# Keys transposed by VectorE and a trip through memory, x fetched by quarters on ScalarE's queue, squares of x added by GpSimd

## The diff under test

VectorE multiplies the keys in place and transposes them within 32 x 32 blocks (`kend_sq`). SyncE stores them with four DMAs (32 features each) into a buffer in device memory in which the blocks change places, and loads them back as `kend_tok`; TensorE's transposes and ScalarE's copies out of PSUM are gone. The loads of x of the blocks from 2 on move from SyncE's to ScalarE's queue, two quarters at the first value tile of the block before, two behind the splits of the first two quarters. The additions of the squares move from VectorE (one operation of 128x768) to GpSimd (two of 128x384); VectorE keeps the last sum. The last state step no longer comes earlier than its turn: what is still behind is flushed ahead of `state_in`.

```diff
@@ -213,7 +213,7 @@
             out.append((kind, b, h))
             if kind in BEHIND:
                 left, kind = BEHIND[kind]
-                lag.append((0 if (b, h) == (OWN - 1, B_HEADS - 1) else left, kind, b, h))
+                lag.append((left, kind, b, h))
 
     out += [("v", 0, 0), ("v_out", 0, 0), ("v", 0, 1), ("v_out", 0, 1)] + prep(1)[0] + [("v", 0, 2), ("v_out", 0, 2)]
     for h, nxt in enumerate(prep(1)[1:]):
...
@@ -239,6 +239,8 @@
             nxt = nxt[1:]
             if b == 1 and n < AHEAD:
                 out.append(("w_split", n, 0))
+    while lag:
+        flush()
     out.append(("state_in", 0, 0))
 
 
...
@@ -259,7 +261,7 @@
 
 
 
-BEHIND = {"gates": (1, "key_t"), "key_t": (0, "state")}
+BEHIND = {"gates": (0, "kend_back"), "kend_back": (1, "state")}
 
 STEPS = steps()
 ACCUMULATOR = 7
...
@@ -515,18 +517,16 @@
         first = P * KT * sum(n for _, n in SUPER[:b]) + P * 2 * n * q
         return x_t[first:first + P * 2 * n].rearrange("(p k c) -> p k c", k=2, c=n)
 
+    kend_rows = [nc.dram_tensor(f"kend_rows{i}", (FULL, P), F32, kind="Internal").ap() for i in range(2)]
+
     block = ctx.enter_context(nc.Block())
 
     @block.sync
     def _(sp):
         def load_x(b, *quarters):
-            c, n = SUPER[b]
-            if b >= 2:
-
-                wait_full(sp, ("f", b - 2, B_HEADS - 1))
             for q in quarters or range(4):
                 k = slice(2 * q, 2 * q + 2)
-                sp.dma_start(x_raw[b % 2][:, k, 0:n], x_of(b, q)).then_inc(x_landed[b % 2][q], 16)
+                sp.dma_start(x_raw[b][:, k, 0:SUPER[b][1]], x_of(b, q)).then_inc(x_landed[b][q], 16)
 
         def load_resident(p):
             if p < PIECES:
...
@@ -541,6 +541,25 @@
 
                 wait_full(sp, last_use(u - RING))
             sp.dma_start(w_raw[u % RING][:], w[u]).then_inc(w_landed[u % RING], 16)
+
+        def store_kend(no):
+
+            n, i = SUPER[no // B_HEADS][1], no % 2
+            sp.wait_ge(kend_squared, no + 1)
+            if no >= 2:
+                sp.wait_ge(kend_back[i], 16 * (no // 2))
+            for g in range(0, P, 32):
+                sp.dma_start(kend_rows[i][0:n, g:g + 32].rearrange("(m a) b -> a m b", a=32),
+                             kend_sq[i][g:g + 32, 0:n].rearrange("a (m b) -> a m b", b=32)).then_inc(kend_stored[i], 16)
+
+        def load_kend(no):
+
+            n, i = SUPER[no // B_HEADS][1], no % 2
+            sp.wait_ge(kend_stored[i], 16 * 4 * (no // 2 + 1))
+            if no >= 2:
+                sp.wait_ge(state_added, no - 1)
+            sp.dma_start(kend_tok[i][:, 0:n // P, :],
+                         kend_rows[i][0:n].rearrange("(t p) d -> p t d", p=P)).then_inc(kend_back[i], 16)
 
         n = SUPER[0][1]
         x_first = x_t[0:P * n].rearrange("(p c) -> p c", c=n)
...
@@ -562,9 +581,11 @@
             sp.dma_start(t[:], a).then_inc(consts_in, 16)
         for u in range(RING):
             load_block(u)
-        for b in range(2, OWN + 1):
-            load_x(b)
-
+        for kind, a, s in STEPS:
+            if kind == "gates":
+                store_kend(B_HEADS * a + s)
+            elif kind == "kend_back":
+                load_kend(B_HEADS * a + s)
         wait_full(sp, ("f", OWN - 1, B_HEADS - 1))
         for q in range(4):
             sp.dma_start(res[:, 2 * q:2 * q + 2, :], x_of(OWN, q)[:, :, OWN_COLS]).then_inc(residual_in, 16)
...
@@ -593,8 +614,23 @@
         pool.memset(start_f[:], 0.0).then_inc(scan_ready, 1)
         pool.memset(weigh[:, :, 0:FULL], 0.0).then_inc(scan_ready, 1)
         pool.memset(weigh[:, :, FULL:FULL + 1], 1.0).then_inc(scan_ready, 1)
+        def add_squares(b, q):
+
+            pool.wait_ge(x_squared, 4 * b + q + 1)
+            if b * 3 + q > 1:
+                pool.wait_ge(x_added, 3 * b + q - 1)
+            for k in range(2):
+                v = x_acc[:, k, 0:SUPER[b][1]]
+                ins = pool.tensor_tensor(v, v, x_sq[(q - 1) % 2][:, k, 0:SUPER[b][1]], ALU.add)
+            ins.then_inc(x_added, 1)
+
         for kind, a, s in STEPS:
-            if kind == "w_res" and a >= RESIDENT - POOL_HEADS:
+            if kind == "x_square":
+                for q in range(1, 4):
+                    add_squares(a, q)
+            elif kind == "x_low" and s:
+                add_squares(a, s)
+            elif kind == "w_res" and a >= RESIDENT - POOL_HEADS:
                 hi, lo, r = resident(a)
                 wait_resident_high(pool, a)
                 for q in range(4):
...
@@ -633,6 +669,12 @@
                 act.wait_ge(x_added, 3 * b + 1)
             dst = x_sq[(q - 1) % 2] if q else x_acc
             act.activation(dst[:, :, 0:n], x_raw[b % 2][:, 2 * q:2 * q + 2, 0:n], ACT.Square).then_inc(x_squared, 1)
+
+        def load_x(b, *quarters):
+
+            for q in quarters:
+                k = slice(2 * q, 2 * q + 2)
+                act.dma_start(x_raw[b % 2][:, k, 0:SUPER[b][1]], x_of(b, q)).then_inc(x_landed[b % 2][q], 16)
 
         for step in STEPS:
             kind, a, s = step
...
@@ -671,6 +713,8 @@
                                          scale=gain[:, kt:kt + 1])
                 ins.then_inc(x_high, 1)
                 square(a, s)
+                if a >= 2 and s < 2:
+                    load_x(a, s + 2)
             elif kind == "w_res" and not high_on_dve(a):
                 hi, _, r = resident(a)
                 act.wait_ge(res_landed[a], 16)
...
@@ -682,6 +726,10 @@
             elif kind == "v_out":
                 step = ("v", a, s)
                 b, n = PLACE[step][0], SUPER[a][1]
+                if 1 <= a < OWN and s == 0:
+
+                    wait_full(act, ("f", a - 1, B_HEADS - 1))
+                    load_x(a + 1, *(range(4) if a + 1 == OWN else (0, 1)))
                 wait_full(act, step)
                 if a >= 2 and s == 0:
 
...
@@ -703,13 +751,6 @@
                 else:
                     act.wait_ge(f_scaled, B_HEADS * a + s + 1)
                     act.activation(f[s % 2][:, 0:n], f[s % 2][:, 0:n], ACT.Sigmoid).then_inc(f_made, 1)
-            elif kind == "key_t":
-                b, tiles = PLACE[step][0], SUPER[a][1] // P
-                wait_full(act, step)
-                if B_HEADS * a + s >= 2:
-                    act.wait_ge(state_added, B_HEADS * a + s - 1)
-                act.activation(kend_tok[s % 2][:, 0:tiles, :], pb[b][:, 0:P * tiles].rearrange(
-                    "p (i d) -> p i d", d=P), ACT.Copy).then_inc(read[b], 1)
             elif kind == "evac":
                 step = ("proj", a, 0)
                 b, n = PLACE[step][0], a[:2]
...
@@ -842,14 +883,10 @@
             ins.then_inc(links["sem"], 1)
             dve.wait_ge(links["sem"], links["n"])
 
-        def add_squares(b, q):
-            if q == 0:
-                return
+        def sum_squares(b, q):
             v = x_acc[:, :, 0:SUPER[b][1]]
-            dve.wait_ge(x_squared, 4 * b + q + 1)
-            dve.tensor_tensor(v, v, x_sq[(q - 1) % 2][:, :, 0:SUPER[b][1]], ALU.add).then_inc(x_added, 1)
-            dve.wait_ge(x_added, 3 * b + q)
             if q == 3:
+                dve.wait_ge(x_added, 3 * b + 3)
                 parts = acc_parts[:, :, 0:SUPER[b][1]]
                 link(dve.tensor_tensor(v[:, 0], v[:, 0], v[:, 1], ALU.add))
                 link(dve.tensor_copy(parts[:, 1], v[:, 0]))
...
@@ -966,9 +1002,11 @@
                                        weigh[:, s, FULL:(first - 1 if first else None):-1],
                                        0.0, ALU.mult, ALU.add).then_inc(f_used, 1)
                 dve.wait_ge(f_used, no + 1)
+                dve.tensor_tensor(keyb[:, 0:n], keyb[:, 0:n], after[:, 1:n + 1], ALU.mult).then_inc(kend_made, 1)
+                dve.wait_ge(kend_made, no + 1)
                 if no >= 2:
-                    wait_full(dve, ("key_t", *divmod(no - 2, B_HEADS)))
-                dve.tensor_tensor(kend[s % 2][:, 0:n], keyb[:, 0:n], after[:, 1:n + 1], ALU.mult).then_inc(kend_made, 1)
+                    dve.wait_ge(kend_stored[no % 2], 16 * 4 * (no // 2))
+                dve.transpose(kend_sq[s % 2][:, 0:n], keyb[:, 0:n]).then_inc(kend_squared, 1)
                 link(dve.tensor_copy(weigh[:, s, FULL:FULL + 1], after[:, 0:1]))
             elif kind == "state_in":
                 dve.wait_ge(consts_in, 16 * 7)
...
@@ -1273,18 +1311,9 @@
                     ins = three_pass(pb[bs[0]][:, 0:t.stop - t.start], wf_hi[:, s, k, :], wf_lo[:, s, k, :],
                                      x_hi[a % 2][:, k, t], x_lo[a % 2][:, k, t], k == 0, k == KT - 1)
                 ins.then_inc(full[bs[0]], 1)
-            elif kind == "key_t":
-
-                if a == 0 and s == 0:
-                    pe.wait_ge(ident_in, 16)
-                pe.wait_ge(kend_made, B_HEADS * a + s + 1)
-                wait_free(pe, step)
-                for i, (t0, _) in enumerate(tiles_of(SUPER[a][1])):
-                    ins = pe.transpose(pb[bs[0]][:, i * P:(i + 1) * P], kend[s % 2][:, t0:t0 + P], ident[:])
```

(18 more changed lines are left out.)

## The computation

```python
def rms_norm(x, g):                                    # x: 2048 prompt and 64 sample tokens of 1024
    y = x * rsqrt(mean(x * x, axis=-1) + EPS)
    return y * g
f = lb + (1 - lb) * sigmoid(x_norm @ w_f)              # forget gates, 4 heads of 128
v = x_norm @ w_i                                       # values, 4 heads of 128
k = 1 - f
# chunk by chunk:
k_end = k * exp(last - cumsum(log f))                  # the key, with what is forgotten after it
S_new = exp(last) * S + einsum('bshd,bshv->bhdv', k_end, v)
```

## The kernel as it stood

| | |
|---|---|
| three timed runs | 407.67, 426.82, 426.69 us |
| profiled execution: its own time, its span | 407.91 us, 406.1 us |
| spans of the 8 cores, granted clock | 405.1 to 406.1 us, 0.993 to 0.998 |
| busy share PE, PEld, DVE, ACT, POOL | 97%, 91%, 65%, 47%, 35% |
| 50 to 200 us: PE idle | none |
| PE waits up to 200 us | 1.9 end_one, 1.2 wi_hi, 0.7 acc_parts, 0.3 x_lo, 0.2 wi_lo |
| POOL busy, 50 to 200 us | 8.0 us between 50 and 80, 1.5 us between 165 and 200 |
| POOL addition 128x256 (L609), x164 | 826 ns mean, 1,031 ns for the 8 up to 200 us |
| DVE addition of squares 128x768 (L850) | 951 ns median |
| DMA share of the 16 engines, 50 to 80, 80 to 110, 110 to 140 us | 2%, 15%, 18% |
| x_raw load, 384 KB, x19: issue to landing | 6.6 us |
| stores of 64 KB, state_first and state_last | 4.2 and 4.0 us |

### One profiled run, no edit

One profiled execution on the slowest core, in us unless ns is written; L12 is line 12 of the kernel. 1 busy time (PEld: TensorE's weight loads), 2 busy tenths in 40 slices (PEclk: granted clock), 3 DMA queues, 4 the chain that ended last, 5 costly groups with the idle time before them and its releaser, 6 DMA issues.

```text
span 406.1 us, 6893 instructions; the slowest of 8 cores (405.1 to 406.1 us)
## 1 busy us (share of the span) xinstructions
PE 393.3 (97%) x2675; PEld 368.3 (91%) x2675; DVE 262.2 (65%) x493; ACT 192.6 (47%) x344; POOL 140.5 (35%) x183
## 2 busy tenths in 40 slices
PE   7899999999999999999999999999999999989994
PEld 6699789988998998998999999989899999989993
DVE  4888996775296499795166678559752163588333
ACT  6747476143524825421243326365553464545551
POOL 2023034000000000000037620475658579599870
PEclk9999999999999999999999999999999999999998
DMA  7995500040013040004133422435324344445402
GB/s 202 338 304 192 154 3 2 0 103 2 0 43 115 2 131 26 0 2 107 46 106 129 125 92 96 146 127 166 107 73 150 117 153 159 155 157 193 170 2 107
DMA packets 17759, 43.68 MB, mean 108 GB/s; under 512 B 2880, under 2 KB 7232, under 8 KB 17728
## 3 DMA queue, kind: packets, MB, share of 16 engines
q1 hardware_dynamic: 15856, 42.46, 32.8%
q10 hardware_dynamic: 1872, 0.80, 0.7%
HBM read 41.38 MB, written 1.87 MB: 106 GB/s over the span
## 4 chain that ended last, share of the span: by engine, by line
PE 87%; DVE 6%; DMA 2%; issue 2%; ACT 1%; SPq 1%; DVEq 0%; ACTq 0%
PE bank L1185 74%; PE bank L1294 3%; DMA wi_raw<-in_w_i 2%; PE bank L1283 1%; DVE x_lo L927 1%; PE bank L1395 1%; PE bank L1252 1%; PE bank L1191 1%; PE bank L1366 1%; DVE x_acc L850 1%; PE bank L1391 1%; PE bank L1380 1%; PE bank L1331 1%; PE bank L1220 1%; PE bank L1341 1%
## 5 line engine op out<-in xcount | busy, mean ns | idle before, releaser
L609 POOL TENSOR_TENSOR w_lo<-w_raw,w_hi 128x256 fp32r<-128x256 f32 x164 | 130.0, 826 | 111.2 <-ACT w_hi L681 111.0
L1185 PE MATMUL bank<-x_hi,w_hi 128*128 128x264 f32 (+1 forms) x272 | 79.8, 293 | 0.0
L1185 PE MATMUL bank<-x_lo,w_hi 128*128 128x264 f32 (+1 forms) x272 | 77.6, 285 | 0.0
L1185 PE MATMUL bank<-x_hi,w_lo 128*128 128x264 f32 (+1 forms) x272 | 77.5, 285 | 0.0
L1185 PE MATMUL bank<-x_hi,wf_hi 128*128 128x384 f32 (+2 forms) x192 | 62.6, 326 | 0.0
L1185 PE MATMUL bank<-x_hi,wf_lo 128*128 128x384 f32 (+2 forms) x192 | 61.7, 321 | 0.0
L1185 PE MATMUL bank<-x_lo,wf_hi 128*128 128x384 f32 (+2 forms) x192 | 61.7, 321 | 0.0
L681 ACT ACTIVATE w_hi<-w_raw 128x1024 fp32r<-128x1024 f32 x50 | 52.5, 1053 | 6.9 <-PE bank L1185 6.9
L1185 PEld LDWEIGHTS bank<-x_hi,w_hi 128*128 128x128 f32 x272 | 51.0, 188 | 1.0 <-issue 0.2
L1185 PEld LDWEIGHTS bank<-x_lo,w_hi 128*128 128x128 f32 x272 | 51.1, 188 | 0.0
L1185 PEld LDWEIGHTS bank<-x_hi,w_lo 128*128 128x128 f32 x272 | 51.0, 188 | 0.0
(11 more groups left out here) (213 smaller groups left out, 753.2 us busy)
## 6 DMA issues: line engine op xcount, KB each, us to landing
w_raw<-in_w SPq DMA_DIRECT2D x50, 512.0 KB, 3.9
x_raw<-in_x_t SPq DMA_DIRECT2D x19, 384.0 KB, 6.6
wf_raw<-in_w_f SPq DMA_DIRECT2D x4, 512.0 KB, 13.0
wi_raw<-in_w_i SPq DMA_DIRECT2D x3, 512.0 KB, 10.4
res<-in_x_t SPq DMA_DIRECT2D x4, 264.0 KB, 5.1
x_raw<-in_x_t SPq DMA_DIRECT2D x4, 256.0 KB, 4.7
out_y<-res SPq DMA_DIRECT2D x2, 396.0 KB, 2.9
wi_raw<-in_w_i SPq DMA_DIRECT2D x2, 256.0 KB, 4.2
```

The source lines that it names most:

```text
L609: ins = pool.tensor_tensor(w_lo[i][:, k], w_raw[i][:, k], w_hi[i][:, k].bitcast(F32), ALU.subtract)
L1185: ins = pe.matmul(out, *pairs[n], start=first and n == 0, stop=last and n == 2)
```

## Expected

The prediction took TensorE to bound the stretch from 50 to 200 us: 407.9 - 6.1 (transposes) - 0.7 (wait for the sum of squares) + 3 (stall at the last keys) = 404 us, range 400.3 to 416 us.

## Timing with the edit

New time over old: 1.0235, so slower.

| | before | changed |
|---|---|---|
| times compared | 407.39, 407.67 us | 416.29, 416.56, 418.43 us |
| ratio | | 1.0235, 95% interval 1.0166 to 1.0303 |
| profiled execution: time, span | 407.91, 406.1 us | 416.29, 414.5 us |
| spans of the 8 cores | 405.1 to 406.1 us | 407.9 to 414.5 us |
| PE waits up to 215 us of the slowest core | 4.3 us | 15.2 us |

The change made the kernel slower by about 9.5 us; that it is slower is clear of the noise, that it is slower by more than 2% is not, since the interval starts at 1.66%. Other executions fell on the program's slower level and are left out of the ratio, so the medians over all runs (417.18 and 422.34 us) say less than it does.

What follows compares the result with a forecast made beforehand.

Steps and rivals of the forecast that it cites:

- TensorE bounds the stretch, and its transposes are saved one for one: From 50 to 200 us TensorE has no idle time; removing 56 transposes saves 0.33 us a group, 6.1 us in all.
- GpSimd's additions are hidden, since it is idle and a block lasts 30 us: GpSimd's slower additions, about 7.5 us a block, fit in a block of some 30 us where GpSimd is idle.
- The wait of 0.7 us for the sum of squares should go: TensorE's wait at the first sum of squares, for a busy VectorE, disappears: 0.7 us saved.
- The trip through memory: single trips fit, only the last stalls, for 3 us: Stores 5.5 us, load 2.5 us, against about 9 us before a head's state matmuls; last three heads stall about 3 us.
- x by quarters on ScalarE's queue is neutral by itself: Forecast of a follow-up run, x of blocks 2 to 5 by quarters on ScalarE's queue: within 1.5 us of before.

## Afterwards

### Why the prediction was wrong

The prediction was 404 us with a range of 400.3 to 416 us, and slower by over 2% had a chance of 0.24; the kernel came out 2.35% slower (interval 1.66% to 3.03%), at 416.3 to 418.4 us. The main cause is that GpSimd's additions of the squares slow the VectorE operations beside them: moving these additions to GpSimd, alone, in the kernel before, costs 5.3 us of the 9.5, a ratio of 1.0129 (1.0104 to 1.0154). The second is the keys' trip through memory, which with the additions back on VectorE stood 3 us above before instead of 6 us below; the x loads beside it are nearly 4 us of that difference.

- **TensorE bounds the stretch, and its transposes are saved one for one: held.** Forecast 0.33 us a group, 6.1 us in all. In the third block, from one sum of squares to the next, TensorE needed 124.54 - 87.11 = 37.43 us before and 122.55 - 86.41 = 36.14 us with keys through memory and no x loads: 1.29 us for four groups of transposes, 0.32 us each, and the same to 0.01 us on each of the eight cores.
- **GpSimd's additions are hidden, since it is idle and a block lasts 30 us: this step failed.** The prediction sized GpSimd's time (7.5 us a block; measured 1.20 us each, or 7.2 us for six) and asked only whether the result would come in time; in its sum the move stood at nothing. It left out what GpSimd does to its neighbour. Beside it, a pair of x_lo operations (the low parts of the split x) took 2.63 instead of 1.15 us and wi_lo 2.06 instead of 1.23 us, in the first block, where VectorE is what TensorE waits for: the waits for x_lo, 0 to 1.7 us on the eight cores of before, became 3.6 to 5.8 us. Some 2 us of them are not GpSimd's: with the additions back on VectorE the slowest core still had 2.2 us. With GpSimd adding on a spare tile that nobody reads, and VectorE's own additions kept, the pairs took 2.33 us and the kernel 2.3% longer, so it needs no hand-over. The rows that told it stood in the trace of before: at 31.95 us, while GpSimd computed wf_lo, the x_lo pair took 1.76 us, at 58.56 us, beside w_lo on GpSimd, a pair took 1.93 us, and wherever GpSimd was idle 1.15 us. The Trainium skill, "SBUF — State Buffer", section "SBUF: two separate sides", states that VectorE and GpSimd share a pair of SBUF ports as "an exclusive lock, not a bandwidth split", which a VectorE operation with two SBUF inputs needs against a GpSimd operation that reads SBUF. By that rule the trace agrees: the two-input operations took 1.5 to 2.3 times as long, while a reciprocal of one input, at 30.63 us in the changed kernel and beside GpSimd, kept its 2.52 us.
- **The wait of 0.7 us for the sum of squares should go: right there, but a larger one came.** The wait, which in the trace of before stands at the second sum, at 49.6 us, went on all eight cores, but a wait of 2.8 us (1.7 to 3.0 us on the eight) came at the sum for the own tokens, where GpSimd's additions ran until 169.2 us and VectorE had been idle for 6.1 us.
- **The trip through memory: single trips fit, only the last stalls, for 3 us: right in kind at the end, mis-sized, and wrong in the middle.** The estimate for the stores was 5.5 us. They took 3.2 us alone and about 5 to 8 us beside x loads, which the prediction treated as independent. The last stall, forecast at 3 us, was 1.6 us; one of 2.4 us near 136 us was not foreseen. With VectorE adding and x fetched, keys through memory stood at 411.4 to 412.0 us against about 408.6; without the fetch of x the middle stall was gone and the ratio to before was 0.9982 (0.9962 to 1.0003). The Trainium skill, "DMA: Bandwidth & Descriptors", section "Issuing engines are not separate DMA queues", says that issuing from several engines saves only the sequencer's time to initiate; this case's stores, issued by SyncE and held up by ScalarE's loads, agree.
- **Granted clock, not in the sum.** After the waits of 2.4 and 2.8 us near 136 and 169 us the granted clock was 0.81, 0.85 and 0.73, 0.93 in windows of 5 us: 3.4 us on the slowest core, 1.7 us behind each wait.
- **x by quarters on ScalarE's queue is neutral by itself: held** (0.9992, 0.9978 to 1.0005).

Keys through memory without x loads gain 0.2% and not the 1.5% of the transposes. On the slowest core's trace 4.1 us more waits stand against the 6.1 us saved: 1.9 us for the last head (0.8 to 1.9 us on the eight cores), 1.1 us for x_lo in the second block and 0.8 us for sums of squares, on every core. The two on VectorE are absent with x on ScalarE's queue alone, so they come with the keys' part, in which VectorE has 0.58 us a transpose more to do; no run took the transposes apart from the rest. The mean span of the cores is 2.0 us shorter than before, as this leaves, but the slowest core of an execution is only 0.8 us shorter. Open: why the cores lie further apart there, and how much of the whole loss comes from the squares on GpSimd meeting the late x at the sixth block, which wasn't tried.

### What to carry to other kernels

Work moved to an idle GpSimd is not free while VectorE is near the critical path: price every two-input SBUF operation of VectorE that runs beside it at up to 2.3 times its time, as here, and look for a place in the trace where the two already overlap. When a value goes through memory, time the trip beside the other DMAs of that moment, whichever engine issues them, and keep its slack above that. Take TensorE's savings by the pitch of the matmuls around, which came out within 0.01 us a group here, and look at the granted clock behind each new stall: two of 2.4 and 2.8 us cost 1.7 us more each.

### What the runs showed of the hardware that was not expected

- A two-input VectorE operation of 128x384 beside GpSimd additions took 1.3 us instead of 0.6 us, while GpSimd's own operation lasted 1.0 to 1.5 us; a scan went from 0.95 to 1.78 us, a product from 0.56 to 1.18 us. One-input operations can suffer too: in the run with the spare tile a VectorE copy of 128x1024, beside GpSimd, took 1.37 us instead of 0.69 us (the cast that makes wi_hi).
- 192 KB in 1,536 pieces of 128 bytes were stored to device memory in 3.2 us from the first issue to that of the waiting load, faster than the 4.0 to 4.2 us that a 64 KB store in larger rows took at another time of the kernel. Beside x loads the same stores took 5 to 8 us, so in this kernel what else the DMA engines moved mattered more than the size of the pieces.
